# Order of the first loads, of the conditioning columns and of the rotary angles in a two-layer hybrid encoder kernel

**Profiler page.** How to read it: one execution, slowest core, us unless ns; L and a number is a source line. 1 busy time by engine, 2 the same in 40 slices (tenths; PEclk the granted TensorE clock), 3 DMA queues, 4 the chain that set the end, 5 groups by cost and what they waited for, 6 DMA issues and landing times.

```text
span 1806.2 us, 26971 instructions
## 1 busy us (share of the span) xinstructions
PE 1752.1 (97%) x10396; PEld 1520.0 (84%) x10396; DVE 1476.9 (82%) x1432; ACT 1083.3 (60%) x955; POOL 73.8 (4%) x133
## 2 busy tenths in 40 slices
PE   6989999999999989999999999999999999999997
PEld 6879998999998879997778888888888888888875
DVE  6877678887868675478998988898998888989898
ACT  3564245433335643357677777777777777777775
POOL 4010000000000100000000000000000000000100
PEclk9999999999999999999999999999999999999999
DMA  8744546989883423268999999999999999999994
GB/s 299 235 146 140 164 164 200 340 299 322 306 274 126 141 70 94 94 211 319 341 347 388 360 373 379 361 379 370 363 391 357 363 381 358 385 370 361 387 392 165
DMA packets 261448, 519.98 MB, mean 288 GB/s; under 512 B 12170, under 2 KB 75892, under 8 KB 261364
## 3 DMA queue, kind: packets, MB, share of 16 engines
q1 hardware_dynamic: 257988, 506.21, 79.1%
q0 software_dynamic: 3376, 12.58, 1.8%
HBM read 510.90 MB, written 7.86 MB: 287 GB/s over the span
## 4 chain that ended last, share of the span: by engine, by line
PE 81%; DVE 11%; ACT 4%; issue 2%; DMA 1%; SPq 0%; DVEq 0%; ACTq 0%
PE bank L1132 17%; PE bank L1134 16%; PE bank L1133 16%; PE bank L1138 8%; PE bank L1140 8%; PE bank L1139 8%; DVE w_lo L1814 2%; DVE w_lo L1974 2%; PE bank L1741 1%; DMA ring<-in_w_in_dram 1%; PE bank L1431 1%; PE bank L1153 1%; PE bank L1462 1%; ACT w_hi L1054 1%; ACT w_hi L767 1%
## 5 line engine op out<-in xcount | busy, mean ns | idle before, releaser
L1974 DVE TENSOR_TENSOR w_lo<-ring,w_hi 128x2048 fp32r<-128x2048 f32 x336 | 767.1, 2290 | 95.8 <-ACT w_hi L1054 91.7
L1054 ACT CAST w_hi<-ring 128x2048 fp32r<-128x2048 f32 x336 | 642.3, 1912 | 136.8 <-PE bank L1134 130.1
L1132 PE MATMUL bank<-w_hi,xg_hi 128*128 128x512 f32 x896 | 357.1, 399 | 0.8 <-DVE w_lo L1974 0.7
L1133 PE MATMUL bank<-w_lo,xg_hi 128*128 128x512 f32 x896 | 353.0, 394 | 0.0
L1134 PE MATMUL bank<-w_hi,xg_lo 128*128 128x512 f32 x896 | 352.9, 394 | 0.0
L1138 PE MATMUL bank<-hT_hi,w_hi 128*128 128x256 f32 x1040 | 300.7, 289 | 11.0 <-DVE w_lo L1814 7.2
L1140 PE MATMUL bank<-hT_hi,w_lo 128*128 128x256 f32 x1040 | 293.2, 282 | 0.0
L1139 PE MATMUL bank<-hT_lo,w_hi 128*128 128x256 f32 x1040 | 293.2, 282 | 0.0
L1814 DVE TENSOR_TENSOR w_lo<-ring,w_hi 128x2048 fp32r<-128x2048 f32 x94 | 214.5, 2289 | 59.6 <-ACT w_hi L767 59.1
L767 ACT CAST w_hi<-ring 128x2048 fp32r<-128x2048 f32 x94 | 179.1, 1908 | 57.4 <-PE bank L1140 56.6
L1138 PEld LDWEIGHTS bank<-hT_hi,w_hi 128*128 128x128 f32 x1040 | 198.2, 191 | 17.5 <-issue 5.8
(11 more groups left out here) (431 smaller groups left out, 2043.8 us busy)
## 6 DMA issues: line engine op xcount, KB each, us to landing
ring<-in_moe_w_gate_dram SPq DMA_DIRECT2D x112, 1024.0 KB, 7.2
ring<-in_moe_w_up_dram SPq DMA_DIRECT2D x112, 1024.0 KB, 7.6
ring<-in_moe_w_down_dram SPq DMA_DIRECT2D x112, 1024.0 KB, 7.3
ring<-in_ada_w_dram SPq DMA_DIRECT2D x48, 1024.0 KB, 6.6
ring<-in_w_in_dram SPq DMA_DIRECT2D x38, 1024.0 KB, 5.2
ring<-in_ffn_w_gate_dram SPq DMA_DIRECT2D x14, 1024.0 KB, 5.8
ring<-in_ffn_w_up_dram SPq DMA_DIRECT2D x14, 1024.0 KB, 6.6
ring<-in_ffn_w_down_dram SPq DMA_DIRECT2D x14, 1024.0 KB, 6.4
```

The costliest lines, as they stand in the source:

```text
L1054: act.copy(w_hi[MOE_BUF[p % NS_MOE]][:], ring[:, p % RING, :]).then_inc(hi_ready, 1)
L1132: pe.matmul(o, xh, wh, start=start, stop=False)
L1133: pe.matmul(o, xh, wl, start=False, stop=False)
L1974: dve.tensor_tensor(w_lo[b][:], ring[:, p % RING, :], f32(w_hi[b][:]), ALU.subtract).then_inc(taken, 1)
```

**Starting point.**

| what | value |
|---|---|
| time, median of 3 runs | 1807.4 us (1806.42 to 1808.14) |
| the profiled execution: its time, its span | 1807.98 us, 1806.2 us |
| busy PE, DVE, ACT | 97%, 82%, 60% of the span |
| DMA, mean over the span | 288 GB/s |
| chain that ended last | PE 81%, DVE 11%, ACT 4%, issue 2%, DMA 1% |
| 5 to 15 us | DMA 375 GB/s, PE busy 5.28 of 10, DVE 5.23 |
| 15 to 25 us | DMA 388 GB/s, PE busy 7.78 of 10, DVE 6.63 |
| 25 to 34 us | DMA 370 GB/s, PE busy 9.00 of 9, DVE 8.47 |
| 34 to 40 us | DMA 277 GB/s, PE busy 3.74 of 6, DVE 3.70 |
| 40 to 44 us | PE busy 4.00 of 4, granted clock 0.58 |
| 44 to 50 us | PE busy 6.00 of 6, granted clock 1.00 |

**Task.**

```python
c_act = jax.nn.silu(c)
for layer in range(2):
    ada = c_act @ ada_w[layer] + ada_b[layer]          # 1024 x 6144
    sh1, sc1, gt1, sh2, sc2, gt2 = jnp.split(ada, 6, axis=-1)
    h = rmsnorm(x, norm_mix_w[layer]) * (1 + sc1) + sh1
    x = x + gt1 * token_mixer(h, positions, w_in[layer], conv_w[layer], ...)
    h = rmsnorm(x, norm_ffn_w[layer]) * (1 + sc2) + sh2
    f = swiglu(h, ...) if layer == 0 else moe_swiglu(h, ...)   # 8 experts, top 2
    x = x + gt2 * f
return rmsnorm(x, final_norm_w)
# token_mixer: h @ w_in is split; q, k, v of one branch go through a 4-tap causal
# convolution and silu, q and k of the other are rotated by sin and cos of
# positions * inv_freq
```

**Modification.** SP loads c by itself into a tile `prm_c` with a semaphore of its own, then three ring units, then x, then the small parameters, then the other ring units. PE transposes c alone first, and ACT reads it for silu straight from the bank; the two transposes of the other parameters come behind the PE part of conditioning units 2 and 3, and DVE copies them to `cols` behind its norm of x. The six warming matmuls ahead of the last conditioning piece are dropped, and those behind it become nine instead of six. DVE computes the conditioning columns and the scale ahead of the low part of the first qkvz unit instead of behind it. The rotary angles are computed in four pieces in units 2 to 5 instead of whole in unit 1, and ACT's Sin moves from unit 3 to behind the last silu.

```diff
--- before.py
+++ after.py
@@ -248,6 +248,7 @@
         m_tmp = wk(8192, KO, T)
         prm_a = wk(14400, P)
         prm_b = wk(14528, P)
+        prm_c = wk(14656, P)[0:KO, :]
         pos_i = wk(14848, 2 * TB)[:, 0:TB].bitcast(I32)
         ang = wk(14860, 6, TB * 2 * HALF)
         invf = wk(15060, 2 * HALF)
@@ -342,8 +343,8 @@
         split_used = sem("split_used")
         x_in = sem("x_in")
         setup_in = sem("setup_in")
+        c_in = sem("c_in")
         setup_b = sem("setup_b")
-        zeroed = sem("zeroed")
         consts = sem("consts")
         pool_c = sem("pool_chain")
         dve_c = sem("dve_chain")
@@ -489,7 +490,7 @@
         fin_s = sem("final_rows_ready")
         stored = sem("stored")
 
-        SETUP_IN = 16 * (2 * L + 4)
+        SETUP_IN = 16 * (2 * L + 3)
         SETUP_B = 16 * (4 + TB)
         SETUP_C = 16 * 3
 
@@ -498,7 +499,7 @@
             level[u % RING] += 16 * (G if key[0] == "wb" else 1)
             landed_at.append(level[u % RING])
         COL_NM, COL_NF, COL_CONV = 0, L * KO, 2 * L * KO
-        COL_AB, COL_C, COL_GN = P, P + L * 48, P + L * 48 + KO
+        COL_AB, COL_GN = P, P + L * 48 + KO
 
 
         att_reader = ["a"] * 3 + ["d"] * 6 + ["a"] * 2 + ["d"] * 2 + ["a"] * 4 + ["d"] * 2
@@ -545,19 +546,21 @@
 
         @block.sync
         def _(sp):
-            for l in range(L):
-                sp.dma_start(prm_a[COL_NM + l * KO:COL_NM + (l + 1) * KO, :],
-                             norm_mix_w[l].rearrange("(r n) -> r n", n=P)).then_inc(setup_in, 16)
-                sp.dma_start(prm_a[COL_NF + l * KO:COL_NF + (l + 1) * KO, :],
-                             norm_ffn_w[l].rearrange("(r n) -> r n", n=P)).then_inc(setup_in, 16)
-            sp.dma_start(prm_a[COL_CONV:P, :],
-                         conv_w.rearrange("l j (t n) -> (l j t) n", n=P)).then_inc(setup_in, 16)
-            sp.wait_ge(zeroed, 1)
-            sp.dma_start(prm_b[0:L * 48, :],
-                         ada_b.rearrange("l (t n) -> (l t) n", n=P)).then_inc(setup_in, 16)
-            sp.dma_start(prm_b[L * 48:L * 48 + KO, :],
-                         c[0].rearrange("(r n) -> r n", n=P)).then_inc(setup_in, 16)
-            sp.dma_start(prm_b[L * 48 + KO:L * 48 + KO + L, :], gdn_norm_w).then_inc(setup_in, 16)
+            sp.dma_start(prm_c, c[0].rearrange("(r n) -> r n", n=P)).then_inc(c_in, 16)
+
+            def small_loads():
+
+                for l in range(L):
+                    sp.dma_start(prm_a[COL_NM + l * KO:COL_NM + (l + 1) * KO, :],
+                                 norm_mix_w[l].rearrange("(r n) -> r n", n=P)).then_inc(setup_in, 16)
+                    sp.dma_start(prm_a[COL_NF + l * KO:COL_NF + (l + 1) * KO, :],
+                                 norm_ffn_w[l].rearrange("(r n) -> r n", n=P)).then_inc(setup_in, 16)
+                sp.dma_start(prm_a[COL_CONV:P, :],
+                             conv_w.rearrange("l j (t n) -> (l j t) n", n=P)).then_inc(setup_in, 16)
+                sp.wait_ge(pool_c, 1)
+                sp.dma_start(prm_b[0:L * 48, :],
+                             ada_b.rearrange("l (t n) -> (l t) n", n=P)).then_inc(setup_in, 16)
+                sp.dma_start(prm_b[L * 48 + KO:L * 48 + KO + L, :], gdn_norm_w).then_inc(setup_in, 16)
 
             def load(u):
                 key = units[u][0]
@@ -583,6 +586,7 @@
                 load(u)
                 if u == 2:
                     sp.dma_start(x_tok, x[0].rearrange("(b p) d -> p b d", p=P)).then_inc(x_in, 16)
+                    small_loads()
             for u in range(RING, U0):
                 load(u)
                 if units[u][0] == ("qkvz", 0, 2):
@@ -648,7 +652,7 @@
                 link(pool.affine_select(out=view, in_=view, compare_op=op, fill=fill, base=base,
                                         pattern=pattern, channel_multiplier=mult))
 
-            pool.memset(prm_b, 0.0).then_inc(zeroed, 1)
+            link(pool.memset(prm_b, 0.0))
             pool.memset(zero_b[:], 0.0)
             pool.memset(eps_c[:], EPS)
             pool.memset(one_c[:], 1.0)
@@ -839,8 +843,8 @@
                     act.activation(hT_hi[:, ko, :], t[:, ko, :], ACT.Identity,
                                    bias=adac[:, l, sh:sh + 1]).then_inc(h_hi_s, 1)
 
-            act.wait_ge(cols_s, 1)
-            act.activation(c_silu[:], cols[:, COL_C:COL_C + KO], ACT.Silu).then_inc(csil, 1)
+            act.wait_ge(prm_t, 1)
+            act.activation(c_silu[:], ps[0][:, 0:KO], ACT.Silu).then_inc(csil, 1)
 
             for l in range(L):
 
@@ -871,12 +875,12 @@
                     act.copy(raw[j % 2][:, :, PAD:], ps[j % 2][:].rearrange("p (a b) -> p a b", a=2)).then_inc(raw_s, 1)
                     if j:
                         silu_of(j - 1)
-                    if l == 0 and j == 3:
-                        act.wait_ge(rope_pre, 1)
-                        act.activation(rope[:].rearrange("p t k e -> p (t k e)"), ang[:, 5, :],
-                                       ACT.Sin).then_inc(rope_s, 1)
                 ahead(("swq", l, 1), 0)
                 silu_of(5)
+                if l == 0:
+                    act.wait_ge(rope_pre, 1)
+                    act.activation(rope[:].rearrange("p t k e -> p (t k e)"), ang[:, 5, :],
+                                   ACT.Sin).then_inc(rope_s, 1)
 
                 product(("swq", l, 1))
                 for tb in range(TB):
@@ -1249,21 +1253,21 @@
 
 
             pe.wait_ge(consts, 1)
-            pe.wait_ge(setup_in, SETUP_IN)
-            pe.transpose(ps[0][:, 0:P], prm_a, ident[:])
-            pe.transpose(ps[0][:, P:2 * P], prm_b, ident[:]).then_inc(prm_t, 1)
+            pe.wait_ge(c_in, 16)
+            pe.transpose(ps[0][:, 0:KO], prm_c, ident[0:KO, 0:KO]).then_inc(prm_t, 1)
 
             for l in range(L):
                 if l == 0:
-                    pe.wait_ge(cols_s, 1)
                     pe.wait_ge(csil, 1)
                     for q in range(NQA):
                         for kh in range(2 if q < NQA - 1 else 0):
                             fed_rows(q, kh)
                         if q == NQA - 1:
                             pe.wait_ge(consts, 3)
-                            warm(6, 1)
                         if q == 1:
+                            pe.wait_ge(setup_in, SETUP_IN)
+                            pe.transpose(ps[2][:, 0:P], prm_a, ident[:])
+                            pe.transpose(ps[2][:, P:2 * P], prm_b, ident[:]).then_inc(prm_t, 1)
                             pe.wait_ge(x_in, 16)
                             turn_in(x_tok, rawx_ps)
                         if q == 2:
@@ -1282,7 +1286,7 @@
                     pe.matmul(ps[4 + j][:], ones[:], sq[j % 2], start=True, stop=True).then_inc(l2_ps, 1)
 
                 if l == 0:
-                    warm(6, 1)
+                    warm(9, 1)
                     pe.wait_ge(ada_s, 1)
                 for j in range(6):
                     if j >= 2:
@@ -1931,33 +1935,37 @@
                 dve.tensor_tensor(dg, wide(ident[:], [P, KO, P], 1),
                                   wide(adac[:, l, v * KO:(v + 1) * KO], [P, KO, P], 2), ALU.mult).then_inc(gtd_s, 1)
 
-            dve.wait_ge(prm_t, 1)
-            dve.tensor_copy(cols[:], ps[0][:, 0:2 * P]).then_inc(cols_s, 1)
             dve.wait_ge(csil, 1)
-            def rotary_angles():
-
-                dve.wait_ge(setup_b, SETUP_B)
-                dve.wait_ge(consts, 2)
-                link(dve.tensor_copy(ang[:, 4, 0:TB], pos_i))
-                for tb in range(TB):
-                    ins = dve.tensor_scalar(ang[:, 0, tb * ROT:(tb + 1) * ROT], invf, ang[:, 4, tb:tb + 1], None, ALU.mult)
-                link(ins)
-                link(dve.tensor_scalar(ang[:, 1, :], ang[:, 0, :], 1.0 / (2 * math.pi), None, ALU.mult))
-                cosines = ang[:, 1, :].rearrange("p (t k e) -> p t k e", t=TB, k=2)[:, :, 1, :]
-                link(dve.tensor_scalar(cosines, cosines, 0.25, None, ALU.add))
+            def rotary_angles(piece):
+
                 magic = 1.5 * 2.0 ** 23
-                link(dve.tensor_scalar(ang[:, 2, :], ang[:, 1, :], magic, None, ALU.add))
-                link(dve.tensor_scalar(ang[:, 2, :], ang[:, 2, :], -magic, None, ALU.add))
                 c1 = 6.28125
                 c2 = float(np.frombuffer((np.frombuffer(np.float32(2 * math.pi - c1).tobytes(), np.uint32)
                                           & np.uint32(0xFFFFF000)).tobytes(), np.float32)[0])
                 c3 = 2 * math.pi - c1 - c2
-                for cpart in (c1, c2, c3):
-                    link(dve.scalar_tensor_tensor(ang[:, 0, :], ang[:, 2, :], -cpart, ang[:, 0, :], ALU.mult, ALU.add))
-                cosines = ang[:, 0, :].rearrange("p (t k e) -> p t k e", t=TB, k=2)[:, :, 1, :]
-                link(dve.tensor_scalar(cosines, cosines, math.pi / 2, None, ALU.add))
-                dve.tensor_scalar(ang[:, 5, :], ang[:, 0, :], 3.1415925, -3.1415925, ALU.min,
-                                  ALU.max).then_inc(rope_pre, 1)
```

(32 more changed lines are left out.)

**Estimate beforehand.** It took the first 60 us to be bound by DMA until the first qkvz unit lands, then by DVE; 2.9 us (low part of unit 1) + 1.4 us (angles) = 4.3 us, giving 1803.1 us, range 1801.3 to 1805.3 us.

**Outcome.** Run time stayed within half a per cent, down by 0.19%.

The changed kernel takes 1804.08 us (median of 20 runs, 1803.2 to 1806.97) against 1807.99 us for the kernel before in the same comparison (20 runs, 1806.16 to 1809.74). The ratio is 0.9981, 95% interval 0.9975 to 0.9988: 3.9 us faster by the medians, 3.4 us by the ratio and 2.2 to 4.5 us by its interval. The profiled execution of the changed kernel has a span of 1803.7 us (before: 1806.2 us).

The account below looks back on a forecast made before the run.

Parts of the forecast that it names:

- The rotary angles: In pieces they leave the chain and fit DVE's idle time of later units; most of the 1.6 us wait goes: 1.4 us.
- The columns ahead of the low part: DVE's low part of unit 1 no longer idles 0.81 us for ACT, done earlier: 2.9 us sooner in all.
- The order of the loads: With c alone ahead, unit stream and first qkvz landing come 2.5 us sooner; first low part about 1.8 us sooner.
- DVE's copy: On DVE, the copy to `cols` waits for PE's rows of unit 3 and two transposes: 1.3 us lost, copy included.
- That it ends on the slower side through the clock: Slower if PE keeps the low clock (0.58) through units 1 and 2, 4 us each: about 1812 us; chance 0.05.
- That little is absorbed later: After the first units: PE is busy 97% of the span, so little should absorb the 4.3 us.

**Why the prediction was right, and where its terms were off.**

It forecast 1803.1 us, 4.3 us faster; 1804.08 us were measured against 1807.99 us, 3.9 us faster. It gave 0.61 to a gain of over 0.2% and 0.34 to one within 0.2%; by the ratio (0.9981) the gain is 0.19%, at the edge of the two. The main cause is that the chain that feeds TensorE's first weight units, on the DMA queues and then on DVE, became shorter in three places: DVE's low part of unit 1 starts 2.32 us sooner, and the first product behind the six units 4.27 us sooner. Four traces, of one execution each, give it as a ladder, by the start of ACT's copy of the first product behind the six qkvz units:

| kernel | mark, us | step |
|---|---|---|
| before | 92.50 | |
| + rotary angles in four pieces | 90.64 | 1.86 |
| + columns ahead of the first low part, warming products moved | 89.42 | 1.22 |
| + c, big units and x ahead of the small parameters (the changed kernel) | 88.23 | 1.19 |

The steps make 4.27 us. The loads and the columns act ahead of the first products, the angles in units 1 to 3. The medians show the sum (3.9 us); of the single parts they show less than the traces (the angles alone: 1.0 us, ratio 0.9991 to 1.0009; with the columns too: 2.1 us).

The last two steps hold for this order only. In the changed kernel with the columns alone put back behind the low part, the first low part and the low part of unit 1 started 1.81 and 1.83 us sooner than in the kernel before (34.79 and 43.27 us), so the earlier loads alone give that much there, and the columns only the last 0.49 us (42.78 us). With the columns behind, the landing of the first qkvz unit sets the first low part; with them ahead, the columns do, and these had gained less. The two parts thus gain some of the same time: 2.3 us at the low part of unit 1 belong to both together. How much is the order and how much one execution stays open within 0.3 us: with the same loads, the first qkvz unit landed between 32.86 and 33.19 us in five traces.

**The rotary angles: said 1.4 us, found 1.86 to 2.10 us.** The prediction took them to be on the chain in unit 1 and to fit into DVE's idle time later, and that they do: done whole again in the otherwise changed kernel, they stretched the way from the product of unit 1 to that of unit 3 from 12.08 to 14.18 us; split alone in the kernel before, they moved the mark by 1.86 us. The term was too small because it was read from a wait of PE (most of the longest, 1.6 us) and not from DVE's delay. The low part of unit 3 in the kernel before, then with the angles split alone (timeline of DVE):

```profile
59.05 2.28 DVE L1814 TENSOR_TENSOR w_lo<-ring,w_hi 128x2048 fp32r<-128x2048 f32 x1
```

```profile
57.19 2.29 DVE L1814 TENSOR_TENSOR w_lo<-ring,w_hi 128x2048 fp32r<-128x2048 f32 x1
```

It starts 1.86 us sooner, as much as the mark. The waits of PE for low parts do not show this: they make 2.0 us in the kernel before and still 1.8 us with the angles split alone. They moved (timeline of PE, kernel before, then split alone):

```profile
53.94 0.35 PE L1138 MATMUL bank<-hT_hi,w_hi 128*128 128x256 f32 x1 [0.48 <-DVE w_lo L1814]
61.48 0.36 PE L1138 MATMUL bank<-hT_hi,w_hi 128*128 128x256 f32 x1 [1.56 <-DVE w_lo L1814]
```

```profile
47.52 0.39 PE L1138 MATMUL bank<-hT_hi,w_hi 128*128 128x256 f32 x1 [1.47 <-DVE w_lo L1814]
59.63 0.36 PE L1138 MATMUL bank<-hT_hi,w_hi 128*128 128x256 f32 x1 [0.33 <-DVE w_lo L1814]
```

The longest, ahead of the product of unit 3, fell from 1.56 to 0.33 us. The 0.48 us ahead of unit 2 were no work of the angles, whose first operation (53.71 us) starts after the low part of unit 2 (51.51 us); they gave way to 1.47 us ahead of unit 1, where PE had finished its product of unit 0 sooner at a higher clock.

**The columns ahead of the low part: right in kind.** The prediction had them end DVE's idle 0.81 us ahead of the low part of unit 1, since ACT could start the high parts sooner. With the columns alone put back behind the low part, that idle stretch came back as 0.79 us. Between two kernels that differ in this place and the warming products, both with the loads as before and at the high clock from 34 us, it is worth 1.22 us; with the new loads it is worth 0.49 us at the low part of unit 1. The warming products are no cause of their own: put back in the changed kernel, in an execution at the high clock from 34 us, they left the mark where it was (88.27 against 88.23 us), since PE, done sooner with its product, waited for DVE's low part anyway.

**The order of the loads: the step that missed its size.** The prediction had the whole stream 2.5 us sooner up to the landing of the first qkvz unit, 1.3 us of that lost to DVE's copy of the parameters, and yet 1.8 us left at the first low part. Its own terms leave 1.2 us, and it gives no reason for the other 0.6 us. Measured were 1.03 us at the first low part, 1.43 us at the modulation (2.1 us said) and 2.32 us at the low part of unit 1 (2.9 us said). Two of its terms were off too.

- The lead did not last along the stream. The first unit and x landed 2.56 and 2.59 us sooner, conditioning unit 3, which now stands behind the small loads in the queue, 1.97 us, the first qkvz unit 1.48 us (33.18 against 34.66 us). From 13.6 to 15.4 us the DMA moved 334 GB/s, in the microsecond before 391; the small loads are seven, 113 KB. The Trainium skill, page "DMA: Bandwidth & Descriptors", section "Queues, rings and completion order", says that on each DMA engine descriptors are taken in the order of the ring; the step from 2.59 to 1.97 us between x and conditioning unit 3, with seven small loads between them, agrees with that. What took the further 0.5 us up to the qkvz unit stays open. It was not the rate, 374 GB/s between the two landings and 375 before, and up to 0.3 us of it can be one execution's.
- DVE's copy cost 2.05 us, not 1.3 us: DVE finished the norm 2.6 us sooner than before (18.75 against 21.36 us), and then stood still 1.59 us, until PE had done its rows of conditioning unit 3 and two transposes, and copied for 0.42 us. Most of the miss is the first point again: these rows ended 1.02 us behind the norm and not 0.46 us, as conditioning unit 3 had kept less of its lead than the norm. Of 2.56 us of lead 0.41 us were left when the conditioning sums ended (33.95 against 34.36 us). Nor would the lost 2.05 us come back in full without the copy: with it moved behind the last sum the columns came 1.29 us sooner, but the mark moved by 0.39 us only, since now the cast of the first qkvz unit (end at 35.09 us) ended the wait.

The angles gave more and the loads less than said. That 4.27 us at the mark came so near to 4.3 us is luck: errors of about 0.5 us on either side cancelled.

**That it ends on the slower side through the clock: it did not.** TensorE did not stay at the low granted clock through units 1 and 2. The first columns are the stretch, then come its length and PE's busy time and operations; the granted clock stands ahead of the last two, DMA share and GB/s. Changed kernel:

```profile
34.00:40.00 6.00, 5.77 (x28) 3.80 (x30) 4.77 (x9) 5.51 (x10) 0.00 (x0) 0.72 0.65 167
40.00:44.00 4.00, 4.00 (x35) 4.00 (x35) 4.00 (x8) 2.91 (x3) 0.00 (x0) 1.00 0.63 215
44.00:60.00 16.00, 15.20 (x124) 14.76 (x123) 14.30 (x31) 8.86 (x10) 0.00 (x0) 1.00 1.06 365
```

It was low within 34 to 40 us, beside the warming products, and high from 40 us on (before: 0.58 from 40 to 44 us, beside the first products; this is a mean, as their first 16 started 0.21 us apart and the later ones 0.12 us). That the clock was higher there is no cause of the gain: in the kernel before with the angles split alone it was 1.00 from 40 to 44 us as well, the product of unit 0 was done 0.92 us sooner for it, and that of unit 1 was not (ACT's copy at 53.58 us, before 53.49 us). A low clock did cost something where it came, ahead of the products: the changed kernel with the angles whole ran at 0.50 from 28 to 40 us, its columns came at 36.10 us instead of 35.16 us, and this delay of 0.94 us was still there in its products of the units behind. From 44 to 50 us, at least, the clock was 1.00 in all eight traces. The Trainium skill, page "TensorE: Matmul & The Clock Gate", section "Wait — 56ns, not 53.3ns?", gives 426.7 ns from start to start of a product of 512 columns at the low clock; the weight loads of the warming products in this stretch, at 35.25, 35.68, 36.10 and 36.53 us, agree.

**That little is absorbed later: right, but one execution can hide it.** The lead is 4.38 us at 400 us. In the two profiled executions it ends at 2.58 us, for another reason, which the section on the hardware shows: two stretches of low clock that only the changed kernel's execution had. The medians over 20 runs keep 3.9 us.

**What to carry to other kernels.**

A term for "the stream starts sooner" ends at the first engine that needs something else: follow the lead from landing to landing, and ask at each copy or transpose put behind the loads which engine must stand still for it, and whether the next limit lies close behind. Small scalar work on the engine that paces the chain costs its length less the idle time that it fills (2.44 us of angle operations put off the next low part by 1.86 us), and little where the engine idles. Read its worth from that engine's next output, not from the waits of the engine behind it: those move from unit to unit while their sum hardly changes. Two parts that end at the same limit don't add up: ask of each what it is worth with the other in place. For a change of 2 us in 1800, one row that both kernels have, behind the last changed instruction, tells parts apart which the medians of a dozen runs do not.

**What the runs showed of the hardware.**

The granted clock also fell in the middle of the kernel, in attention stages where PE works with short gaps, in some executions and not in others, with the same instructions. From 630 to 640 us (columns as above), the kernel before and then the changed one:

```profile
630.00:640.00 10.00, 7.61 (x31) 3.49 (x29) 9.63 (x19) 7.33 (x34) 0.00 (x0) 1.00 0.00 0
```

```profile
630.00:640.00 10.00, 7.61 (x31) 4.10 (x30) 7.98 (x14) 6.05 (x21) 0.00 (x0) 0.83 0.00 0
```

The longest wait of PE from 615 to 640 us in the changed kernel was 1.3 us, so no long pause went before the fall. The timelines of ACT put its price at 1.2 us. The same silu operation, the kernel before and the changed one:

```profile
703.92 0.60 ACT L964 ACTIVATE work<-bank 128x512 f32<-128x512 f32 x1 [3.31 <-PE bank L1140]
```

```profile
700.72 0.60 ACT L968 ACTIVATE work<-bank 128x512 f32<-128x512 f32 x1 [3.30 <-PE bank L1144]
```

The lead had been 4.39 us at 601 us; here it is 3.20 us. A second stretch (0.96 from 780 to 820 us, 1.00 before) took 0.6 us more: at 905 us the lead is 2.58 us. The price of the first was seen twice: the kernel with the copy to `cols` behind the last sum had 0.83 from 630 to 640 us too, and its lead over the kernel with the order of the loads as before fell from 1.58 us near 90 us to 0.37 us at 699 us. The kernel with the order of the loads as before kept 4.34 us at 704 us, at a clock of 1.00 from 630 to 640 us, though its mark near 90 us was 1.19 us behind the changed kernel's; it had got the difference back by 140 us (the same table load of ACT at 139.63 and 139.59 us), where it had 1.00 from 120 to 132 us and the two others 0.86. Such draws are as large as a part of this change. They were seen in single traces. Among the eight traces of this case the clock was low from 120 to 132 us in three (0.86), from 630 to 640 us in two (0.83) and from 780 to 820 us in five (0.96); in how many of the timed runs is not known.
